# Norm sums by one matmul, earlier first loads and a reordered last third in a decoder layer on eight cores

## The diff under test

1. Twelve norms (`SINGLE`: f1 of B0 and B1, mixer and f2 of the four prompt blocks, final of A0 and A1) get two more adds on VectorE behind the two pair adds (`one`: 128x1024, then 128x512, bf16), and TensorE sums one tile by one matmul in place of four.
2. Two norms of `WHOLE` (`ASCOME`: the first one, and the final one of B1b) start their 8 matmuls as the squares come, each behind a wait of its own, in place of one wait for the last square.
3. Loads at the start: A1's `x` on SyncE's queue, and the second gu slab on GpSimd's, wait for A0's last quarter (`xp 3`) in place of the first slab; the third slab waits for A1's `x` in place of the second slab; the fourth waits for the sample's `x`, which is loaded behind A1's.
4. The last third of the last phase (f2 of B) is ranked block by block (B0, then S, then B1, gate, up and down each) in place of slab by slab, and the last 11 loads of the FFN's stream may run 10 slabs ahead in place of 4 (`late`).

`down_half` and `down_half_x` only take their width from the table; nothing else about them changes.

```diff
+SINGLE = ("F1B0", "F1B1", "MA0", "MA1", "MB0", "MB1", "F2A0", "F2A1", "F2B0", "F2B1", "ZA0", "ZA1")
+ASCOME = ("F1A0", "ZB1b")
 WHOLE = ("F1A0", "ZB1a", "ZB1b", "ZS")
...
     def norm_sum(self, nid, b, sq, slot, squared):
...
-        tiles = range(8) if nid in WHOLE else (0, 1, 4, 5)
-        self.group(ps[:, 0:W], [(C.onesm[:], sq[:, c, 0:W]) for c in tiles]).then_inc(*self.filled(slot, "sum", nid))
+        tiles = range(8) if nid in WHOLE else (0,) if nid in SINGLE else (0, 1, 4, 5)
+        for c in tiles:
+            if nid in ASCOME:
+                self.pe.wait_ge(*self.ev("sq", nid, c))
+            ins = self.pe.matmul(ps[:, 0:W], C.onesm[:], sq[:, c, 0:W], start=(c == 0), stop=(c == tiles[-1]))
+        ins.then_inc(*self.filled(slot, "sum", nid))
...
+    def one(self, nid, sq):
+
+        e = self.dve
+        for half in range(2):
+            e.wait_ge(*self.ev("pair", nid, half))
+        e.tensor_tensor(sq[:, 0:2, :], sq[:, 0:2, :], sq[:, 4:6, :], ALU.add).then_inc(*self.up("pair", "four", nid))
+        e.wait_ge(*self.ev("four", nid))
+        e.tensor_tensor(sq[:, 0, :], sq[:, 0, :], sq[:, 1, :], ALU.add).then_inc(*self.up("pair", "one", nid))
...
-    def slab_stream(loads, depth, after, early=0):
+    def slab_stream(loads, depth, after, early=0, late=0):
         for i, (key, src, n) in enumerate(loads):
-            keys = [] if i < max(depth, early) else [("spent", loads[i - depth][0])]
+            ahead = NSLAB if i >= len(loads) - late else depth
+            keys = [] if i < max(ahead, early) else [("spent", loads[i - ahead][0])]
...
-                rank = (5, PHASE[F], t, 0, fl, bi)
+                rank = (5, PHASE[F], t, LAST[b], 0, fl) if t == 2 and F == ("f2", "B") else (5, PHASE[F], t, 0, fl, bi)
...
-                rank = (5, PHASE[F], t, 1, bi if t == 2 else d // 2, i if t == 2 else bi)
+                rank = (5, PHASE[F], t, LAST[b], 1, i) if t == 2 and F == ("f2", "B") else (5, PHASE[F], t, 1, bi if t == 2 else d // 2, i if t == 2 else bi)
...
+    LAST = {"B0": 0, "S": 1, "B1": 2}
...
     def summed(nid, b, sq, kind="side"):
         if nid in WHOLE:
-            squared = [at_last[nid, x] for x in (ACT, DVE) if (nid, x) in at_last]
+            squared = [at_last[nid, x] for x in (ACT, DVE) if (nid, x) in at_last] if nid not in ASCOME else [("sq", nid, 0)]
         else:
             squared = [("pair", nid, 0), ("pair", nid, 1)]
+            if nid in SINGLE:
+                yield need(DVE, *squared)
+                E.one(nid, sq)
+                squared = [("one", nid)]
...
-        for b, after in (("A1", [("slab", (("f1", "A"), "gu", 0))]), ("S", [("xin", "A1")])):
+        for b, after in (("A1", [("xp", 3)]), ("S", [("xin", "A1")])):
...
-    K.begin(slab_stream(ffn_loads(), 4, {0: [("xp", 1)], 1: [("slab", (("f1", "A"), "gu", 0))], 2: [("slab", (("f1", "A"), "gu", 1))], 3: [("xin", "A1")]}, 6), (1,))
+    K.begin(slab_stream(ffn_loads(), 4, {0: [("xp", 1)], 1: [("xp", 3)], 2: [("xin", "A1")], 3: [("xin", "S")]}, 6, 11), (1,))
```

More of the change, by code:

```diff
@@ L266, in pair, with one @@
     def pair(self, nid, b, sq, half, keys): pass
+    def one(self, nid, sq): pass
     def norm_apply(self, nid, gi, b, dst, rs, part, fr): pass
@@ L373, in down_half @@
     def down_half(self, F, t, nf, d, b, half, key, slot):
-        C, f0 = self.C, FCOL[b] + 256 * half
+        C, W, f0 = self.C, WIDTH[b + "ab"[half]], FCOL[b] + 256 * half
         w = self.slab(key)
@@ L379, in down_half @@
         dw = w[:, 0:2 * nf * 128].rearrange("p (d f c) -> p d f c", d=2, f=nf)
-        self.group(ps[:, 0:256], [(dw[:, d % 2, f, :], C.a[:, f, f0:f0 + 256]) for f in range(nf)]).then_inc(*self.filled(slot, "dnh", F, t, b, half, d))
+        self.group(ps[:, 0:W], [(dw[:, d % 2, f, :], C.a[:, f, f0:f0 + W]) for f in range(nf)]).then_inc(*self.filled(slot, "dnh", F, t, b, half, d))
     def norm_sum(self, nid, b, sq, slot, squared):
@@ L864, in down_half_x @@
         C, e = self.C, self.dve
-        x = C.X[b][:, d, 256 * half:256 * half + 256]
+        x = C.X[b + "ab"[half]][:, d, :]
         e.wait_ge(*self.full(slot))
         e.wait_ge(*self.ev("x", F, t - 1, b, d))
-        e.scalar_tensor_tensor(x, C.psb[slot[0]][:, 0:256], 0.5, x, ALU.mult, ALU.add).then_inc(*self.taken(slot, "x", F, t, b + "ab"[half], d))
+        e.scalar_tensor_tensor(x, C.psb[slot[0]][:, 0:WIDTH[b + "ab"[half]]], 0.5, x, ALU.mult, ALU.add).then_inc(*self.taken(slot, "x", F, t, b + "ab"[half], d))
     def square_v(self, nid, b, c, sq, keys):
@@ L1226, in store @@
             c0, t0 = XOFF["B1"] + 2048 * half, 256 * (b == "B1b")
-            out, x = (a[:, c0:c0 + 2048].rearrange("p (c t) -> p c t", c=4)[:, :, t0:t0 + 256] for a in (C.y_d, C.xT))
+            out, x = (a[:, c0:c0 + 2048].rearrange("p (c t) -> p c t", c=4)[:, :, t0:t0 + WIDTH[b]] for a in (C.y_d, C.xT))
         e.dma_start(out=out, in_=x).then_inc(*self.dma("yout", "yout", b, half))
```

## The program it belongs to

```
var = mean(x*x); rmsnorm(x, g) = x * rsqrt(var + 1e-6) * g
x += 0.5 * swiglu(rmsnorm(x), ffn1)                 # 1024 -> 2816 (gate, up) -> 1024
proj = rmsnorm(x) @ w_in                            # 1024 -> 1536: LRU input, gate, pooling input
x += concat(gelu(gate) * rglru(conv(u)), pool(u_pool)) @ w_out
x += cross_attend(rmsnorm(x), memory K and V)       # 4 heads, 256 memory tokens
x += 0.5 * swiglu(rmsnorm(x), ffn2)
y = rmsnorm(x)                                      # final norm
```

## Where the time went without the edit

| what | value |
|---|---|
| time, median of 3 runs | 1368.64 us (1362.98 to 1369.09) |
| profiled execution, its own time | 1365.77 us |
| its span on the slowest core (core 3) | 1364.2 us |
| spans of the eight cores | 1354.3 to 1364.2 us |
| TensorE busy | 1335.2 us (98%), 8016 matmuls |
| VectorE busy | 692.9 us (51%) |
| ScalarE busy | 582.2 us (43%) |
| GpSimd busy | 147.7 us (11%) |
| chain that ended last | TensorE 93%, DMA 6%, VectorE 1% |
| HBM traffic | 277.75 MB read, 15.87 MB written |

### Its profile

One profiled execution on the slowest core, in us unless ns is written; L12 is line 12 of the kernel. 1 busy time (PEld: TensorE's weight loads), 2 busy tenths in 40 slices (PEclk: granted clock), 3 DMA queues, 4 the chain that ended last, 5 costly groups with the idle time before them and its releaser, 6 DMA issues.

```text
span 1364.2 us, 24194 instructions; the slowest of 8 cores (1354.3 to 1364.2 us)
## 1 busy us (share of the span) xinstructions
PE 1335.2 (98%) x8016; PEld 693.6 (51%) x8016; DVE 692.9 (51%) x1347; ACT 582.2 (43%) x1031; POOL 147.7 (11%) x311
## 2 busy tenths in 40 slices
PE   6999899999999999999999999999999999999996
PEld 2565555555446544555544555445544455555555
DVE  4433214347655675556577557766442852313227
ACT  3332232322874368544528844687523341010124
POOL 1111010000001110101111111111111110000000
PEclk8999999999999999999999999999999999999998
DMA  7899995534644575359676866977799795334203
GB/s 178 151 167 190 183 210 119 105 61 64 119 81 124 101 122 83 75 139 158 121 122 108 150 146 152 155 137 156 151 161 169 132 215 102 57 64 73 41 0 140
DMA packets 49318, 170.01 MB, mean 125 GB/s; under 512 B 5680, under 2 KB 9776, under 8 KB 48176
## 3 DMA queue, kind: packets, MB, share of 16 engines
q0 software_dynamic: 39600, 141.97, 59.7%
q1 hardware_dynamic: 9600, 26.50, 5.8%
HBM read 277.75 MB, written 15.87 MB: 215 GB/s over the span
## 4 chain that ended last, share of the span: by engine, by line
PE 93%; DMA 6%; DVE 1%; issue 0%; ACT 0%; DVEq 0%; SPq 0%; ACTq 0%; POOLq 0%
PE psb L325 85%; PE psb L501 4%; DMA slab<-f1gu 2%; PE psb L346 2%; DMA pmk<-R 2%; DMA qk_s<-R 2%; PE psb L544 1%; DVE xT L893 1%; DMA xT<-x 0%; PE psb L571 0%; PE psb L557 0%; ACT R L647 0%; PE psb L580 0%; DVE xT L861 0%; DVE R L912 0%
## 5 line engine op out<-in xcount | busy, mean ns | idle before, releaser
L325 PE MATMUL psb<-hF,slab 128*128 128x512 bf16 (+1 forms) x3360 | 634.2, 349 | 4.9 <-DMA slab<-f1gu 4.9
L325 PEld LDWEIGHTS psb<-hF,slab 128*128 128x128 bf16 x3360 | 299.9, 98 | 316.9 <-issue 12.0
L325 PE MATMUL psb<-a,slab 128*128 128x512 bf16 (+2 forms) x1816 | 334.2, 342 | 2.1 <-DVE R L912 2.1
L853 DVE TENSOR_TENSOR a<-sgt,psb 128x512 bf16<-128x512 f32 (+1 forms) x220 | 132.7, 607 | 343.3 <-PE psb L325 298.7
L606 ACT ACTIVATE sgt<-psb 128x512 f32<-128x512 f32 (+1 forms) x220 | 116.2, 533 | 364.2 <-PE psb L325 347.8
L325 PEld LDWEIGHTS psb<-a,slab 128*128 128x128 bf16 x1816 | 162.2, 98 | 155.9 <-issue 3.4
L861 DVE SCALAR_TENSOR_TENSOR xT<-psb,xT 128x512 f32<-128x512 f32 (+1 forms) x232 | 137.5, 606 | 124.3 <-PE psb L325 123.8
L606 ACT ACT_TABLE_LOAD x47 | 60.3, 1283 | 70.5 <-PE psb L325 47.0
L325 PE MATMUL psb<-hM,slab 128*128 128x512 bf16 x384 | 84.9, 379 | 0.0
L612 ACT ACTIVATE hM<-xT 128x512 bf16<-128x512 f32 (+1 forms) x85 | 48.0, 594 | 65.7 <-DVE xT L861 39.4
L325 PEld LDWEIGHTS psb<-hM,slab 128*128 128x128 bf16 x384 | 37.5, 98 | 45.3 <-issue 0.2
(11 more groups left out here) (182 smaller groups left out, 1071.5 us busy)
## 6 DMA issues: line engine op xcount, KB each, us to landing
slab<-f1gu POOLq DMA_DIRECT2D x44, 512.0 KB, 7.7
slab<-f2gu POOLq DMA_DIRECT2D x44, 512.0 KB, 7.4
slab<-win POOLq DMA_DIRECT2D x30, 512.0 KB, 7.2
slab<-wout POOLq DMA_DIRECT2D x20, 512.0 KB, 6.5
slab<-qk_s POOLq DMA_DIRECT2D x16, 512.0 KB, 4.8
slab<-vo_s POOLq DMA_DIRECT2D x16, 512.0 KB, 5.7
slab<-ck POOLq DMA_DIRECT2D x16, 512.0 KB, 7.5
slab<-cv POOLq DMA_DIRECT2D x16, 512.0 KB, 7.4
```

The lines of the kernel that those rows point to most:

```text
L325: ins = self.pe.matmul(out, l, r, start=(i == 0), stop=(i == len(pairs) - 1))
L853: e.tensor_tensor(C.a[:, fl, f0:f0 + W], C.sgt[i][:, 0:W], C.psb[slot[0]][:, 0:W], ALU.mult).then_inc(*self.taken(slot, "a", F, t, fl, b))
```

## Timing with the edit

Run time went down by 0.61%.

The changed kernel takes 1358.0 us (median of six runs). The kernel before takes 1368.64 (its first three runs) or 1366.6 (with two more). The ratio of that series is 0.9939 (95% interval 0.9924 to 0.9954): 8.3 us faster. A second comparison (e5) gave 0.9922 (0.9905 to 0.9939), 10.7 us. The forecast was 12.2 us and 1355 us.

The account below looks back on a forecast made before the run. TensorE's dense matmul stream was taken as the bound; 7.8 (matmuls) + 2.9 (start) + 1.5 (tail) = 12.2 us, giving 1353.6 from the profiled 1365.8 or 1356.4 by the median. It said 1355 us, range 1346 to 1365.

Parts of the forecast that it names:

- Twelve norms: Norm sums on TensorE: 36 matmuls of 0.2158 us go, 7.8 us gained; the added VectorE adds taken as 0.
- Rival D: Norm sums: the removed matmuls were worth only 131 ns each, 3.1 us less gain, 1358; chance 0.04.
- First sum: Start: its matmuls run some 2 us earlier, but TensorE then waits longer for the second slab; worth 0.
- First loads: Start: second slab lands 2.4 us earlier and the third slab's 0.53 us wait goes; -2.9 us.
- Rival C: Start and memory stretch: the clock does not fall after the wait and the memory waits may go; 1346; chance 0.12.
- Memory stretch: Two store waits of 2.1 and 3.7 us: issue and consumption shift together, so 0; ends -5.8 and +5.
- My own sign of being wrong: Forecast is wrong if TensorE's mid-kernel waits sum to over 5 us, or the stores take 30 us.
- Last third and tail: End of the kernel: tail 12.0 to 9.9 us, less 0.6 us net added to the stream ahead; -1.5 us.
- The sum: Whole kernel: 7.8 + 2.9 + 1.5 = 12.2 us faster.
- A: Mid-kernel norm sums: late sums stop the FFN matmuls and new waits give most back; 1363; chance 0.15.
- B: Saturated memory stretch: both stores take over 31 us, the waits grow by 20 us, 1375, slower; chance 0.04.
- E: Last third: late eleventh slab or ScalarE table loads make TensorE wait 3 to 8 us; 1360; chance 0.05.

Follow-up runs that it names:

- e5: The changed kernel with no edit, measured again beside the kernel before in many runs on one chip: ratio 0.9922, 10.7 us faster.
- e1: The kernel before with only the twelve single norm sums; loads, first sum and last third as before: ratio 0.9951 to it, 6.7 us faster.
- e12: The changed kernel with neither the first sum nor B1b's last sum taken as its squares come: ratio 0.9943 to the kernel before, 7.8 us faster.
- e2: The kernel before with only the new order of the first loads: ratio 0.9992 to it, 1.1 us faster.
- e3: The kernel before with only the last third's new order and the late eleventh slab: ratio 1.0002 to it, gain -0.3 us.
- e4: The changed kernel with its first loads in the order of the kernel before: ratio 0.9938 to the kernel before, 8.5 us faster.
- e7: The changed kernel with its fourth slab issued when A1's x is in, not behind the sample's: ratio 0.9931 to the kernel before, 9.5 us faster.
- e6: The changed kernel with a third buffer for folded matrices, which also moved the planner's order: ratio 0.9924 to the kernel before, 10.4 us faster.
- e9: The changed kernel with a third buffer for folded matrices, every engine's order kept: ratio 0.9861 to the kernel before, 19.0 us faster.
- e11: As e9, with the fourth slab issued when A1's x is in: ratio 0.9867 to the kernel before, 18.2 us faster.
- e10: The changed kernel, same order, with half of each of eight weight slabs left out (result wrong): ratio 0.9860 to the kernel before, 19.2 us faster.

## Review

### Why the prediction held in the total, and where it missed

**Twelve norms, -7.8 us.** Right. The profile counts 7980 matmuls in place of 8016, 36 fewer, and the rows of the sums show where. For `hM`, before and after, on core 1:

```profile
L325 PE MATMUL psb<-hM,onesm x60: 216/379/635, 14.4 to 1349.7; 128*128 128x512 bf16 x52, 128*128 128x128 bf16 x8
```

```profile
L394 PE MATMUL psb<-hM,onesm x30: 219/379/379, 10.4 to 1311.6; 128*128 128x512 bf16 x22, 128*128 128x128 bf16 x8
```

That is 30 fewer; over `yM` the 512-wide ones fall from 12 to 6. The second new add takes 0.425 us, where the estimate was 0.42. TensorE waits for none of the single sums, and e1 gives 6.7 us (4.8 to 8.8). The Trainium skill ("TensorE: Matmul & The Clock Gate", section "Back-to-back issue gap") would make it 4.7 us, just outside that interval on the low side. Rival D is thus unlikely rather than excluded by the time alone.

**First sum, 0.** The mechanism is right: on late core 1 of e12 the wait for the second slab is 0.69 us in place of core 0's 3.24. The size is open between 0 and 0.9 us.

**First loads, -2.9 us.** Near it at the start. I compare the openings of A1 in the one profiled execution of each kernel, where 8 more matmuls (1.73 us) now stand ahead of it. On the early cores it comes at 38.4 on the mean, before at 39.8: 3.1 us gained. On the late ones it comes at 42.4, before at 43.2: 2.6 gained. In e2, with the loads alone, the gain is 2.0 and 1.9. On core 0 the second slab is worked on at 26.19, against the forecast 27.0. But the fourth load, which now waits for the sample's `x` and was taken to cost nothing, is waited for on every late core (0.82 to 2.58 us). Core 0 has it worst: issued at 30.88 the load took 8.04 us, and TensorE wanted it at 36.6. There the start gains 0.4 us (44.30 against core 3's 42.97 + 1.73), and the wait for the third slab, which was to go, is 0.50. Rival C's kept clock came on two early cores, 5 and 7, whose eight matmuls on the second slab take 1.89 us behind waits of 2.87 and 1.85; on core 0 they take 3.33.

**Memory stretch, 0.** This is the step that failed. "Issue and consumption shift together" looked only at times. The new waits of the first loads are also inputs of the planner, and it laid out the side work and SyncE's queue anew: before, three `qk_s` stores stand in a row, after, a load of `x` stands between the second and the third. In the four kernels with the old first loads (before, e1, e3, e4) the 16 late cores wait 0 to 7.6 us for the folded buffers, 3.3 on the mean. In the five with the new ones (e2, after, e5, e7, e12) the 20 late cores wait 6.0 to 8.2, 6.8 on the mean. The other wait of this stretch (`DVE R`, 2.1 in the earlier trace rows) shrinks from 1.6 to 0.9. Both together grow by 2.8 us, within the +5 that I had as an end, and the lower clock behind the wait comes on top (1.65 us on core 0). On the late cores this takes back the start's gain: on the whole e2 puts the loads at 1.1 us, and e4 puts them at -0.2 or 2.2, by which result of the changed kernel it is held against. My own sign of being wrong, waits in mid-kernel of over 5 us, came true with it (6.36 on core 0). That the loads' edit lengthens the wait is shown by these nine executions, one for each run. Whether it is the moved order or the earlier issue is not separated.

**Last third and tail, -1.5 us.** The parts are as said: wait 1.05 for 1.0, none for the eleventh slab, tail 9.5 for 9.9 (the items of that sum add up to 10.0). By itself (e3) no gain can be told from nothing, and B1b's sum there lacks `ASCOME`, worth 1.0 us.

**The sum, 12.2 us.** Measured 8.3 and 10.7. On the early cores it holds (mean span 1354.3 before, 1343.3 after: 11.0); the late ones gain 9.0, 3.2 short of the sum, and they set the time. The parts one by one give 7.5 (6.7 + 1.1 - 0.3), all three without `ASCOME`; what is left to 8.3 or 10.7 is within their errors.

**The number.** 1355 leaned on one profiled execution of before, 1365.8 us; the median of its 42 runs in four series is 1369.9. From that, 12.2 us less would be 1357.7, and 1358.0 was measured, in the first series alone; that the two numbers meet is in part luck. I had seen that the median lay 2.9 us higher and went halfway.

**Rivals.** A (waits at the sums) did not come, but e6 shows the mechanism. Of B's two stores one grew to 24.82 us, short of its 31, and the other (`pmk`) shrank to 17.67; 20 us of waits never came. B also takes both for stores of 128 KB, but only `pmk` is, and `qk_s` is 512 KB. E did not come.

### What to carry to other kernels

Where a planner sets the order, an edit in one place is an edit everywhere: compare the order in the stretches that the edit doesn't name, and when you test a buffer or a wait, freeze the order first (e6 against e9: 8.6 us apart by their ratios with the same third buffer). A wait for a buffer whose store runs in saturated DMA can take back what was gained ahead of it; here one more buffer was worth 8 us or more, the earlier loads 0 to 2. And read all cores, over several runs: one trace gave that wait as 3.7 us where other cores and runs of the same order gave 0 to 7.5.

### What the hardware showed unexpectedly

**Pairs.** One core of each pair ends later than its partner: before, 148 pairs in 37 runs are 10.6 us apart by the median (2.3 to 17.2). From 100 to 150 us the changed kernel's late core 0 moves 183 GB/s and its early partner 198. The Trainium skill ("HBM Reference", section "Specifications (TRN2)") says that the two cores of a domain share its bandwidth. These two rates don't show that a shared limit was reached, and no run here idled one core of a pair, so contention between partners is argued and not shown. In the changed kernel the pairs are 12.1 us apart by the median. Without the wait for the folded buffers it is 3.0 us (e9) and 4.8 (e11), and with fewer bytes 3.4 (e10). So the wait and the clock behind it make most of the gap in this kernel, and the start, where the late cores open A1 4.0 us later (42.4 against 38.4), leaves the rest.

**A wait can cost more than its length.** On core 0 6.36 us of standing were followed by 1.65 us lost at the lower clock (0.66 granted on the mean of 150 to 160 us).
